# Moving the shared expert's up product, and the load into the slot that it frees, one expert round later

**Trace summary.** How to read it: one execution, slowest core, us unless ns; L and a number is a source line. 1 busy time by engine, 2 the same in 40 slices (tenths; PEclk the granted TensorE clock), 3 DMA queues, 4 the chain that set the end, 5 groups by cost and what they waited for, 6 DMA issues and landing times.

```text
span 1319.1 us, 25797 instructions
## 1 busy us (share of the span) xinstructions
PE 1222.7 (93%) x11196; PEld 838.6 (64%) x11196; DVE 280.5 (21%) x720; ACT 239.5 (18%) x534; POOL 2.8 (0%) x13
## 2 busy tenths in 40 slices
PE   6999999999998898889899999999999898988897
PEld 4566587676765565656565658866767565656664
DVE  1252353101011010111034525511111010101012
ACT  2363122101010110011034521411001101000102
POOL 0000000000000000000000000000000000000000
PEclk9999999999998898899899999999999999999989
DMA  9879839999999999999966753999999999999994
GB/s 398 334 314 354 345 134 424 420 425 424 424 426 424 428 426 426 428 422 420 419 284 237 264 214 154 410 420 424 423 427 424 424 426 426 429 424 427 418 420 182
DMA packets 54115, 496.96 MB, mean 377 GB/s; under 512 B 9104, under 2 KB 9360, under 8 KB 12048
## 3 DMA queue, kind: packets, MB, share of 16 engines
q1 hardware_dynamic: 49968, 493.75, 90.0%
q10 hardware_dynamic: 4064, 2.00, 0.5%
HBM read 493.73 MB, written 2.00 MB: 376 GB/s over the span
## 4 chain that ended last, share of the span: by engine, by line
PE 57%; DMA 35%; DVE 3%; SPq 2%; issue 1%; ACT 1%; DVEq 0%
DMA gu<-in_exp_w_both 32%; PE PS L2259 18%; PE PS L1759 7%; PE PS L2182 5%; PE PS L2091 4%; PE PS L2297 4%; PE PS L2189 4%; PE PS L1701 2%; DMA arena<-in_exp_w_both 2%; PE PS L1669 1%; SPq L632 1%; PE PS L2140 1%; DMA gu<-in_w_in_wide 1%; PE PS L1882 1%; PE PS L1893 1%
## 5 line engine op out<-in xcount | busy, mean ns | idle before, releaser
L2259 PE MATMUL PS<-gu,arena 128*32 128x256 f32 (+1 forms) x4000 | 339.1, 407 | 66.6 <-DMA gu<-in_exp_w_both 46.1
L2259 PEld LDWEIGHTS PS<-gu,arena 128*32 128x32 f32 (+1 forms) x4000 | 196.4, 119 | 212.3 <-issue 83.4
L2182 PE MATMUL PS<-arena 128*128 128x128 f32 x1408 | 176.3, 278 | 0.5 <-ACT arena L1091 0.5
L2182 PEld LDWEIGHTS PS<-arena 128*128 128x128 f32 x1408 | 164.0, 192 | 18.3 <-issue 17.2
L2259 PE MATMUL PS<-arena 128*32 128x256 f32 (+1 forms) x768 | 175.4, 387 | 0.0
L2297 PE MATMUL PS<-dn,arena 128*32 128x512 f32 (+1 forms) x976 | 160.1, 595 | 1.6 <-DVE arena L1578 1.6
L2189 PE MATMUL PS<-arena 128*128 128x256 f32 x704 | 160.2, 380 | 0.0
L2297 PE MATMUL PS<-arena 128*32 128x512 f32 (+1 forms) x368 | 152.1, 595 | 0.0
L2189 PEld LDWEIGHTS PS<-arena 128*128 128x128 f32 x704 | 130.2, 190 | 19.1 <-issue 3.3
L1584 DVE TENSOR_TENSOR arena<-arena,PS 128x256 f32<-128x256 f32 x44 | 18.5, 421 | 546.6 <-ACT arena L1087 546.6
L2259 PE MATMUL PS<-xh,arena 128*32 128x256 f32 x608 | 133.3, 389 | 0.0
(11 more groups left out here) (265 smaller groups left out, 1022.0 us busy)
## 6 DMA issues: line engine op xcount, KB each, us to landing
gu<-in_exp_w_both SPq DMA_DIRECT2D x64, 2048.0 KB, 25.4
dn<-in_exp_w_down SPq DMA_DIRECT2D x80, 1024.0 KB, 24.1
gu<-in_exp_w_both SPq DMA_DIRECT2D x44, 1024.0 KB, 15.1
arena<-in_exp_w_down SPq DMA_DIRECT2D x42, 1024.0 KB, 24.7
gu<-in_w_ada_pieces SPq DMA_DIRECT2D x20, 2048.0 KB, 9.1
arena<-in_exp_w_both SPq DMA_DIRECT2D x18, 2048.0 KB, 23.8
xh<-in_exp_w_both SPq DMA_DIRECT2D x12, 2048.0 KB, 34.1
gu<-in_w_in_wide SPq DMA_DIRECT2D x8, 2048.0 KB, 14.5
```

The lines of the kernel that those rows point to most:

```text
L2182: ins = mmul(PS[:, 4, (c % 4) * P:(c % 4) * P + P], h_tok[:, g, c], onehot[b][:, g], start=(g == 0), stop=(g == 1))
L2259: ins = mmul(PS[w * h:w * h + w, 5, FF * half:FF * half + FF], xg[:, k, w * h:w * h + w], weights[half][:, k], start=(k == 0), stop=(k == ...
```

**Old kernel.**

- time, median of 3 runs (lowest to highest): 1316.24 us (1315.61 to 1318.78)
- the profiled execution's own time: 1320.9 us
- span of the profiled execution: 1319.1 us
- TensorE busy: 1222.7 us, 93%
- VectorE busy: 280.5 us, 21%
- ScalarE busy: 239.5 us, 18%
- load queue (q1), share of 16 DMA engines: 90.0%, 493.75 MB
- chain that ended last: PE 57%, DMA 35%, DVE 3%, SP's queue 2%

**Reference program.**

```python
def swiglu(x, w_gate, w_up, w_down):
    return (jax.nn.silu(x @ w_gate) * (x @ w_up)) @ w_down

def moe_ffn(h, lw):
    ...
    routed = moe_dispatch(x, eidx, gates, lw['exp_w_gate'], lw['exp_w_up'], lw['exp_w_down'])
    shared = swiglu(x, lw['sh_w_gate'], lw['sh_w_up'], lw['sh_w_down'])
    return (routed + shared).reshape(B, L, D)
```

**Patch.** Two things move. The shared expert's up product, 16 products of 128 x 256, stands in trio 3 instead of trio 2 (`UP_AT` from 2 to 3; VectorE's product that reads it follows by the same constant). The load of trio 4's second expert into D_, with the wait for the shared piece ahead of it, stands one round later: behind the down loads of trios 3 and 4 and the loads of A (trio 4) and C_ (trio 5), and ahead of F and S_ (trio 5). No load and no product is added or removed.

```diff
-UP_AT, DOWN_AT = 2, 4
+UP_AT, DOWN_AT = 3, 4
...
                 sp.wait_ge(S["up_done"], r0 + 5)
                 load_to(3, (F,), x3[2:])
                 load_to(4, (B,), x4[:1])
-
-                sp.wait_ge(S["weights_used"], number[("shared", l, 0)] + 1)
-                load_to(4, (D_,), x4[1:2])
                 sp.wait_ge(S["down_done"], r0 + 5)
                 load_dn_to(3, (F,), x3[2:])
                 load_dn_to(4, (B, D_), x4[:2])
...
                 sp.wait_ge(S["up_done"], r0 + 6)
                 load_to(4, (A,), x4[2:])
-                load_to(5, (C_, F, S_), x5)
+                load_to(5, (C_,), x5[:1])
+
+                sp.wait_ge(S["weights_used"], number[("shared", l, 0)] + 1)
+                load_to(4, (D_,), x4[1:2])
+                load_to(5, (F, S_), x5[1:])
                 sp.wait_ge(S["down_done"], r0 + 6)
                 load_dn_to(4, (A,), x4[2:])
                 load_dn_to(5, (C_, F), x5[:2])
```

**Estimate beforehand.** The prediction took the load queue, saturated at 424 GB/s in both expert stages, as the bound. With bytes and products unchanged and no queue gap, its terms summed to 0 us, perhaps a few tenths: 1316.4 us, range 1314.6 to 1319.6.

**Effect.** About level: a run takes 0.28% more time than it did.

| | before | after |
|---|---|---|
| time, median of 15 runs (lowest to highest) | 1315.13 us (1313.59 to 1318.78) | 1319.68 us (1315.70 to 1320.75) |
| ratio to before, 95% interval | | 1.0028 (1.0020 to 1.0036) |
| the profiled execution's own time, span | 1320.9, 1319.1 us | 1318.25, 1316.4 us |

The changed kernel is slower by 0.28%, 3.7 us by the ratio (2.6 to 4.7).

A forecast was written before the change was run, and what follows sets the result against it.

The forecast's parts named there:

- what bounds the kernel, and that nothing can be gained: Both expert stages: the load queue, at 424 GB/s, is the bound; over 0.3% faster is impossible, chance 0.03.
- the landings up to the fourth trio: First layer: load F lands 14.7 us after issue, at 302.9; TensorE is ready for the fourth trio at 299.3.
- the fourth trio's gate and up at 7 us: First layer: the fourth trio's gate and up start when F lands at 302.9 and end at 310.0.
- 2.8 us of queue left are enough: First layer: D_'s slot is free at 322.4, the queue has work to 325.2, so its load follows without a gap.
- the late fifth trio costs nothing by itself: Each layer: the fifth trio starts 4.0 us later, absorbed by 18.4 us of older queue work at 377.8; cost 0 us.
- the way to slower: Load start-up over 2.8 us or a later shared product idles the queue; 2 us per layer make 1320.2 us; slower 0.13.

**Why the prediction was right that the change stays within 0.3%, and wrong on its sum.**

The prediction said 1316.4 us, range 1314.6 to 1319.6, with 0.84 on a difference within 0.3%. Measured was 1319.68 us and a ratio of 1.0028 (1.0020 to 1.0036): within 0.3% by its middle value, but a real slowdown of 3.7 us, with a median 0.08 us over the upper end of the range, where the sum said 0. The forecast named the right limit, and its sum missed; that the loss stayed just under 0.3% was luck, as nothing in the working bounded it there.

**The main cause.** In the expert stages the load queue is saturated, and its idle time is not made up. The change lets it run empty: the load into D_, which the fifth trio needs, has to wait for the shared up product, which now stands one round later, and when it is issued the queue has run out of work. It is issued later still since the fourth trio's gate and up took 8.80 and 10.01 us instead of 6.95. The profile after shows 236 GB/s for 5 us in the first layer, and 326 and 216 GB/s in two such stretches in the second, against 423 to 424 with work: 5.8 us of queue. With the product alone moved and the loads left in their old order, the queue lost some 40 us and the kernel took 37.4 us more (one run). With the shared product put ahead of the fourth trio's gate and up, so that the slot is free in time, the stretch at D_ was gone and the kernel took 1316.79 us, ratio 1.0011 instead of 1.0028.

**Right: what bounds the kernel, and that nothing can be gained.** A queue at 424 GB/s through the whole stage has nothing to give; the change removes no byte. No run came out faster than the kernel before.

**Right: the landings up to the fourth trio.** The prediction had the fourth trio's last load, into F, land 14.7 us after its issue as before, and TensorE, 6.9 us early, wait 3.6 us for it. It landed after 14.71 us, and TensorE waited 3.8 us.

**Wrong: the fourth trio's gate and up at 7 us.** The prediction reckoned them at the length that they had had before, 6.95 us, though they now stood behind a wait. They took 8.80 us in the first layer and 10.01 in the second. TensorE had stood idle for 3.8 us ahead of them, and the records show a granted clock of 0.50 from 300.5 to 303 us, inside them, that is 1.2 GHz of 2.4. The Trainium skill, page "TensorE: Matmul & The Clock Gate", section "What's actually happening", has the array's clock fall to 1.2 GHz when it idles and return with activity; the trace agrees, 0.50 behind the wait. The fall isn't certain: with one more load put ahead of the one into D_, the same wait of 3.75 us was followed by 7.11 us at 1.00 in the first layer and by 9.82 us in the second. With 8 useless products, 3.66 us in all, in that wait the granted clock was 1.00, gate and up took 7.11 us, and the kernel took 1316.50 us, ratio 1.0007 (0.9995 to 1.0018). So by the middle values these 1.9 and 3.1 us carry most of the loss, though TensorE isn't the bound: they delay the moment at which a slot comes free.

**Wrong: 2.8 us of queue left are enough.** The prediction let the load into D_ follow without a gap, with 2.8 us of older work ahead of it. It put its issue 34.2 us after that of F and the end of the older work 37.0 us after it. Measured was an issue after 36.2 us (320.07 - 283.91) and 37.4 us (958.41 - 921.03), so 0.8 us were left in one layer and none in the other. And even 2.8 us would have been at the limit: the end of the older work was reckoned by landings, and a load into the emptied queue took 7.72 and 7.54 us for 4.95 us of transfer, so 2.6 to 2.8 us must lie ahead of a load for the queue to stay busy. The Trainium skill, page "DMA: Bandwidth & Descriptors", section "Anatomy of one DMA — SWDGE (gpsimd) path", gives a fixed cost of about 2.0 us for a load, for another way of issuing than SyncE's; measured here are 2.6 to 2.8 us. With the 8 useless products in the wait the issue came after 34.4 us (319.48 - 285.11) in the first layer, nearly as predicted, and the queue still lost about 0.9 us. In the second layer the load into A, too, came late, 25.1 us after F (946.10 - 921.03), where the older work ended 27.0 us after it (14.7 + 4.95 + 7.4): 2.0 us were left, and 1.2 us were lost.

**Right in its outcome, argued from the wrong place: the late fifth trio costs nothing by itself.** The prediction said that 4 us of lateness vanish, since 18.4 us of older work lay in the queue at 377.8 us and some 14 would be left. The fifth trio started 6.0 and 6.5 us late, at 379.5 us a load took 28.19 us, so 13.3 us of older work were left, and with the shared product put ahead of the fourth trio's gate and up the fifth trio started as late, and the kernel lost 1.4 us and not 3.7. But the release that comes first is the fifth trio's own, some 45 us earlier, and the prediction did not look there. In the changed kernel it went well (426 GB/s from 334 to 345 us). With the load into F of the sixth trio ahead of the one into D_, the fifth trio's gate and up ended only at 345.7 us, their release found the queue empty (249 GB/s in 5 us), and the kernel took 1321.57 us, ratio 1.0041.

**Right: the way to slower.** The prediction named as the strongest way to slower that the shared product ends later than reckoned or that a load needs longer than 2.8 us to start, with an idle queue of 2 us in each layer and 1320.2 us, 4 us more. The product did end later, and the kernel took 3.7 us more; that lies just under the 0.3% to which the chance of 0.13 belonged. A chance that small was bold for a case that hung on a margin of 2.8 us.

**Not in the prediction: the new order of the loads costs without the product.** With the shared product back in the third round and only the loads in the new order the kernel took 1319.56 us, ratio 1.0032 (1.0021 to 1.0043). The load into D_ had been 4.95 us of work that bridged the time until the down loads; without it the queue fell to 262 and 288 GB/s for 5 us. With the product moved, too, the third round is shorter, the down loads are issued 11.2 us after F and not 18.2, and this gap is gone (433 GB/s from 288.0 to 300.5 us); another one opens at D_. The new order in turn spares the product's move its 37.4 us. Both together cost 3.7 us, no less than the order alone by the intervals.

**Left open.** The idle stretches of the profiled execution sum to 5.8 us, and the ratio says 3.7 (2.6 to 4.7). The traces settle part of it. Counted from the third trio's start, the last gate-and-up load of each layer is issued 2.4 and 3.2 us later than before, 5.6 us in all, so the lost queue time is still there some 300 us on. But the way from there to the stage's end is 1.4 and 1.2 us shorter than in the profiled execution of before, in which gate and up of one of the last experts took 6.09 and 6.58 us, at a granted clock of 0.60 and 0.55, where the changed kernel had 5.35 and 5.25 us. The stages end 1.0 and 2.0 us later, 3.0 in all. Whether the kernel before is always that slow at the end, or only in its one profiled execution, wasn't tried, and so the loss lies between 3.0 and 5.6 us by the traces. For the other kernels two such bounds take in the measured loss as well, for the product alone 37.1 and 39.7 us with 37.4 measured. The exception is the order alone: 0.7 to 3.3 us by the traces, 4.2 (2.8 to 5.7) by the ratio. Its profiled execution was the fastest of its 12 runs, so what sets its usual time isn't fully seen.

The 15 runs of the changed kernel spread from 1315.70 to 1320.75 us. A clock that falls in some executions and not in others would do that, but only one of them was traced, so that is not shown.

**What to carry to other kernels.**

Where one queue is the bound, draw up for each release how much work lies in the queue at that moment, at the thinnest place and not on average; a margin under what a load takes beyond its transfer (here 2.6 to 2.8 us) counts as empty. A wait on the bound queue's issuer holds back all loads behind it, so a load that bridges a gap is worth its place, even when it isn't needed for long. An engine off the bound may run slower behind a wait (here 8.80 and 10.01 us for 6.95), and the slot that it frees late is then paid by the queue.

**What the runs showed of the hardware.**

A wait of 3.8 us on TensorE was followed by gate and up products of 8.80 and 10.01 us instead of 6.95, at a granted clock down to 0.50; with the wait filled they took 7.11 us at 1.00. Once, in the run with one more load ahead of the one into D_, they took 7.11 us at 1.00 behind a wait of 3.75 us, too. Work whose result nobody reads thus made a load-bound kernel quicker, from a ratio of 1.0028 to 1.0007.

A load of 2.1 MB into a queue that had just run out landed 7.54 and 7.72 us after its issue, 2.6 and 2.8 us over its transfer at 424 GB/s.
